# A transformer block on eight cores: V in one sweep of 512 columns, weights as halves of the contraction, keys right behind Q

## The chip, the cores and the metric

The kernel runs as one program on the 8 cores of a Trainium2 chip. Every core takes 128 of the 1,024 tokens as its own. No core waits for another: each computes the values and keys of all tokens itself. The metric is the device time of one execution, which is that of the slowest core, in microseconds (us).

## What is computed

The reference, cut to what matters (D = 1024, 1,024 tokens, chunks of 64 tokens):

```python
xn = rms_norm(x, norm_mix_g)
qa, ka, va, qb, kb, vb, gl = split(xn @ w_in)      # 512, 128, 128, 512, 512, 512, 2048 columns
gates = sigmoid(gl + gate_bias)                    # two branches of 1024
ya = sliding_window_sink_attention(qa, ka, va, sinks) @ w_up_a     # 8 heads, 2 kv heads, 2 chunks back
yb = differential_attention(qb, kb, vb, lam, subln_g) @ w_up_b     # 4 heads of 2 x 64, all tokens back
x = x + (gates[0] * ya + gates[1] * yb) @ w_out
xn2 = rms_norm(x, norm_ffn_g)
# per token and head (8 heads): scores against 2 x 128 subkeys, the best 16 of 128 x 128 experts,
# h = xn2 . u[expert], act = gelu(h) * softmax share, sum of act * v[expert]
x = x + peer_ffn(xn2, peer_wq, peer_subkeys, peer_u, peer_v)
return rms_norm(x, norm_final_g)
```

## The kernel before

**Two halves.** A list of steps, `FRONT`, takes a core from its inputs to the first experts. Another, `BACK`, fetches 128 expert rows per token (`indirect_dma_start` on GpSimd, one gather of 1 MB for each of 128 picks, 14 buffers), multiplies and adds them. Each engine walks the same lists in order and carries out the part of a step that is its own, so the lists set the order on every engine. The DMA queue (SP) has an order of its own, written out by hand.

**Precision.** The tokens `xT` (transposed, times the norm's gain) and most weights are each kept as a high part and a low rest. `three_pass` makes three products of them: high by high, high by low, low by high. The high part is a copy on ScalarE (`w_hi`, `x_hi`), the low part a subtraction on VectorE (`w_lo`, `x_lo`, the helper `minus`). A step ("split", n) does both for weight chunk n. W and U chunks are used as they came.

**Chunks.** The weights lie in device memory as 37 chunks of 1 MB, in the order of `CHUNKS`: V (values), Q (queries), SW (keys and values of the sliding window), K (keys), G (gates), U (up), O (out), W (queries of the experts). A chunk holds all 1,024 rows of 256 columns. A raw chunk has a buffer by `raw_slot`, a split one by `split_slot`. A load waits until the chunk that had its buffer before was split or used, and a split until the chunk whose split buffer it takes was used (`used_wait`).

**Stages on TensorE before:** the first value chunk for all 8 tiles of 128 tokens ("slots"; slot 0 is the core's own), the four Q chunks for slot 0, SW, then the second value chunk for all slots with the window attention's small steps between its products, then the keys of four heads in halves of 512 tokens with scores, softmax and attention between them, gates, up, merge, out, and the expert queries and scores. The first expert that VectorE finds (`first_picks`) lets GpSimd issue the first gather.

**Squares.** The norm's factor of each token comes from the rows of x (`x_raw`, steps "square", ScalarE), and is needed when values leave PSUM ("value_out") and, spread over a row by a product with ones ("spread"), for the keys.

## Time and profile before

| | |
|---|---|
| median of 3 runs | 639.03 us (635.99 to 639.41) |
| profiled execution, its own time | 633.81 us |
| its span, first to last instruction, slowest core (core 3) | 631.8 us |
| spans of the eight cores | 623.3 to 631.8 us |
| busy in the span: TensorE products, VectorE, ScalarE, GpSimd | 80%, 55%, 31%, 19% |
| moved by DMA | 182.73 MB, mean 289 GB/s |

PE is TensorE (products), DVE is VectorE, ACT is ScalarE, POOL is GpSimd, SP the engine that issues the plain loads. A number in brackets at a row's end is idle time before it and what ended it. Times in a trace are in us from the start of that core's span. All rows are of core 3 unless another is named. Lines such as L936 are lines of the kernel.

### The profile page before, as it was taken

How to read it: one execution, taken by the hardware profiler on the slowest of the kernel's cores; microseconds unless marked ns; L12 is line 12 of the kernel's file. 1: busy time of each engine (PE TensorE's matmuls, PEld its weight loads, DVE VectorE, ACT ScalarE, POOL GpSimd, SP SyncE). 2: the span in 40 equal slices, each digit the busy share in tenths (PEclk: the TensorE clock that was granted, in tenths of full speed). 3: DMA queues.
4: the chain of work that ended last, by engine and by line, in shares of the span. 5: the costliest groups of instructions: out<-in, count | busy, mean ns of one | idle time of the engine just before them, and what ended most of it. 6: DMA issues, size and time to landing. Idle time of an engine off the chain costs nothing.

```text
span 631.8 us, 6011 instructions; the slowest of 8 cores (623.3 to 631.8 us)
## 1 busy us (share of the span) xinstructions
PE 502.4 (80%) x2122; PEld 323.6 (51%) x2122; DVE 349.7 (55%) x829; ACT 196.2 (31%) x396; POOL 122.6 (19%) x133
## 2 busy tenths in 40 slices
PE   1997999999999969698668766676778567757895
PEld 1997898788998959443223322232223223323341
DVE  4944313456957455995645645565555664333344
ACT  3547952246763313241031031021120131111123
POOL 0000000000000050254322232333223223322300
PEclk9997999999999998799887788887878898787899
DMA  8988062026999689999999999999999999999994
GB/s 253 319 258 288 7 267 101 1 71 231 346 334 305 246 275 349 316 310 340 345 342 347 336 321 340 343 340 341 335 323 344 344 340 344 324 336 342 345 347 173
DMA packets 27966, 182.73 MB, mean 289 GB/s; under 512 B 3488, under 2 KB 4000, under 8 KB 7328
## 3 DMA queue, kind: packets, MB, share of 16 engines
q0 software_dynamic: 18576, 134.23, 62.1%
q1 hardware_dynamic: 9360, 48.12, 22.4%
q8 instruction: 17, 0.28, 0.2%
q14 instruction: 13, 0.11, 0.1%
HBM read 181.81 MB, written 0.52 MB: 289 GB/s over the span
## 4 chain that ended last, share of the span: by engine, by line
DMA 43%; PE 42%; DVE 7%; ACT 3%; issue 2%; another core or an unknown queue 2%; SPq 0%; POOL 0%; DVEq 0%; ACTq 0%; POOLq 0%
DMA expert_rows<-experts,expert 39%; PE banks L726 15%; PE banks L182 6%; PE banks L184 6%; PE banks L183 6%; DMA w_raw<-weights 4%; PE banks L481 3%; DVE expert_rows L1209 3%; PE banks L461 2%; PE banks L453 1%; DVE w_lo L936 1%; DVE x_gained L993 1%; ACT w_hi L736 1%; DVE xT L936 1%
## 5 line engine op out<-in xcount | busy, mean ns | idle before, releaser
L726 PE MATMUL banks<-expert_rows,diag 128*128 128x512 f32 x512 | 272.0, 693 | 97.3 <-ACT diag L911 97.3
L726 PEld LDWEIGHTS banks<-expert_rows,diag 128*128 128x128 f32 x512 | 111.0, 223 | 257.6 <-issue 133.8
L1209 DVE CUSTOM_DVE_ANT_0 expert_rows<-expert_rows,banks 128x1024 f32<-128x1024 f32 x128 | 155.4, 1220 | 152.3 <-DMA expert_rows<-experts,expert 151.9
L436 POOL DMA_INDIRECT expert_rows<-experts,expert x127 | 120.5, 949 | 477.2 <-PE banks L726 228.7
L182 PE MATMUL banks<-w_hi,xT 128*128 128x256 f32 x240 | 71.5, 298 | 18.6 <-DVE w_lo L936 18.4
L905 ACT ACTIVATE act<-hidden,rstd_sb 128x4 f32<-128x4 f32 (+2 forms) x39 | 11.6, 296 | 225.9 <-DVE hidden L1209 225.9
L936 DVE TENSOR_TENSOR w_lo<-w_raw,w_hi 128x2048 fp32r<-128x2048 f32 (+1 forms) x22 | 48.3, 2194 | 51.0 <-ACT w_hi L736 50.7
L183 PE MATMUL banks<-w_lo,xT 128*128 128x256 f32 x240 | 69.6, 290 | 0.0
L184 PE MATMUL banks<-w_hi,xT 128*128 128x256 f32 x240 | 69.5, 290 | 0.0
L911 ACT ACTIVATE diag<-ident_sb,act_w 128x128 f32<-128x128 f32 x128 | 41.9, 391 | 68.1 <-DVE act_w L1214 66.2
L182 PEld LDWEIGHTS banks<-w_hi,xT 128*128 128x128 f32 x240 | 47.7, 199 | 19.7 <-issue 13.9
L183 PEld LDWEIGHTS banks<-w_lo,xT 128*128 128x128 f32 x240 | 47.8, 199 | 0.2 <-issue 0.2
L184 PEld LDWEIGHTS banks<-w_hi,xT 128*128 128x128 f32 x240 | 47.7, 199 | 0.0
L736 ACT ACTIVATE w_hi<-w_raw 128x2048 fp32r<-128x2048 f32 (+1 forms) x22 | 40.0, 1828 | 16.2 <-DMA w_raw<-weights 13.1
L481 PE MATMUL banks<-xn2T,w_raw 128*128 128x128 f32 x256 | 33.3, 287 | 5.1 <-issue 4.3
L481 PEld LDWEIGHTS banks<-xn2T,w_raw 128*128 128x128 f32 x256 | 31.8, 203 | 5.9 <-issue 5.9
L182 PE MATMUL banks<-xT,w_hi 128*128 128x512 f32 x64 | 25.6, 401 | 0.0
L184 PE MATMUL banks<-xT,w_lo 128*128 128x512 f32 x64 | 25.0, 391 | 0.0
L183 PE MATMUL banks<-xT,w_hi 128*128 128x512 f32 x64 | 24.9, 390 | 0.0
L461 PE MATMUL banks<-w_raw,oT 128*128 128x256 f32 x64 | 14.3, 379 | 0.0
L182 PEld LDWEIGHTS banks<-xT,w_hi 128*128 128x128 f32 x64 | 12.0, 188 | 2.7 <-issue 0.4
L184 PEld LDWEIGHTS banks<-xT,w_lo 128*128 128x128 f32 x64 | 12.0, 188 | 2.6
(192 smaller groups left out, 440.7 us busy)
## 6 DMA issues: line engine op xcount, KB each, us to landing
w_raw<-weights SPq DMA_DIRECT2D x32, 1024.0 KB, 10.1
x_gained<-x_turned SPq DMA_DIRECT2D x8, 512.0 KB, 11.8
x_raw<-x_rows SPq DMA_DIRECT2D x8, 512.0 KB, 16.3
expert_rows<-experts,expert POOLq DMA_INDIRECT x127, 27.1
w_raw<-weights SPq DMA_DIRECT2D x2, 512.0 KB, 9.7
gate_bias_sb<-gate_bias SPq DMA_DIRECT2D x1, 1024.0 KB, 6.0
subkeysT<-subkeys SPq DMA_DIRECT2D x1, 1024.0 KB, 9.9
diff_tab<-diff_bias SPq DMA_DIRECT2D x1, 512.0 KB, 18.1
```

The source lines that it names most:

```text
L182: nc.tensor.matmul(out, ah, bh, start=first, stop=False)
L183: nc.tensor.matmul(out, ah, bl, start=False, stop=False)
L184: return nc.tensor.matmul(out, al, bh, start=False, stop=last)
L436: eng.indirect_dma_start(rows[j % ROWS][:, :], None, experts, bass.IndirectOffsetOnAxis(expert[:, j:j + 1], 0)).then_inc(row_in[j % ROWS], 16)
L461: last = nc.tensor.matmul(to, left[:, k, :], raw[raw_slot(n)][:, k, :], start=start and k == k0, stop=stop and k == k1 - 1)
L481: last = nc.tensor.matmul(to, raw[raw_slot(n)][:, k, i * P:(i + 1) * P], x2T[:, k, :], start=k == 0, stop=k == KT - 1)
L726: last = nc.tensor.matmul(bank[:, 2 + b, :], diag[j % DIAGS][:, :], rows[j % ROWS][:, D + b * 512:D + (b + 1) * 512], start=False, stop=j ...
L736: nc.scalar.activation(dst, src, ACT.Copy, scale=scale).then_inc(S[name], 1)
L905: nc.scalar.activation(act[:, g], hidden[:, g], ACT.Gelu, scale=rs[:, 12:13]).then_inc(S["gelued"], 1)
L911: nc.scalar.activation(diag[j % DIAGS][:, :], ident, ACT.Copy, scale=act_w[:, j:j + 1]).then_inc(S["diag_made"], 1)
L936: nc.vector.tensor_tensor(dst, src, f32(hi), ALU.subtract).then_inc(S[name], 1)
L1209: nc.vector.tensor_tensor_reduce(out=u, in0=u, in1=x_ps, scale=1.0, scalar=0.0, op0=ALU.mult, op1=ALU.add, accum_out=hidden[:, j:j + 1]).t ...
```

## The change

**Weights.** For V, Q, G, U and O a chunk is now half of the contraction (512 rows) by 512 columns, so that chunks 2i and 2i+1 together give 512 columns; `wide` lays two 256-column rows of the buffer side by side, and `half_product` runs 4 k-tiles with 512 columns moving. The size of a chunk stays 1 MB. SW, K and W stay as they were. U's halves are the two branches.

**Values.** V is one sweep: both V chunks come first, each slot has a PSUM bank of its own, and a slot's sum is begun with the first half and finished with the second. The first chunk comes in three pieces (256, 256 and 512 KB), the transposed tokens of slots 0 to 3 in halves (`X_PIECES`).

**Order.** The rows of x come right behind (a third before the third weight chunk, the rest before the fourth), and all squares are done before the sweep ends. `spread` stands ahead of Q. Keys begin right behind SW. The window attention's scores, softmax and turning stand among the first keys. In `scores` the products with rows 0 to 63 and 64 to 127 alternate (before: three of the one, then three of the other), and so do the heads in `swa_scores`. Splits 9 and 10 stand earlier. `up`, `merge` and `out` work on pairs of chunks, except that the last 512 output columns are taken as two parts of 256.

```diff
-CHUNKS = ([("V", 0), ("Q", 0), ("Q", 1), ("Q", 2), ("Q", 3), ("SW", 0), ("V", 1), ("K", 0), ("K", 1)]
+CHUNKS = ([("V", 0), ("V", 1), ("Q", 0), ("Q", 1), ("Q", 2), ("Q", 3), ("SW", 0), ("K", 0), ("K", 1)]
...
-EARLY_RAW = 3
+EARLY_RAW = [0, 1, 2, 10, 0, 1, 2, 10, 0]
...
+X_PIECES = ([(s, 0, HALF) for s in range(NEAR)] + [(s, HALF, KT) for s in range(NEAR)]
+            + [(s, 0, KT) for s in range(NEAR, SLOTS)])
+FIRST_PIECES = [(0, 1), (1, 2), (2, 4)]
...
+FRONT = [
+    ("first_high", 0), ("gain", 0), ("first_low", 0), ("low", 0), ("first_high", 1), ("first_low", 1),
...
+def wide(t, k, cols=slice(None)):
+
+    return t[:, 2 * k:2 * k + 2, :].rearrange("p i c -> p (i c)")[:, cols]
...
+            load_x(2)
             load(2)
+            eng.dma_start(ident, ident_d).then_inc(S["ident_in"], 16)
+            for s in range(3, SLOTS):
+                eng.wait_ge(S["x_lo"], x_piece(s - 3, KT) + 1)
+                load_x(s)
             load(3)
...
-            eng.wait_ge(S["x_lo"], SLOTS)
-            load_x(2)
             load(4)
             load(5)
...
+            def half_product(to, left, n, start, stop, cols=slice(None), k0=0, k1=HALF):
+
+                u, first = split_slot(n), HALF * (CHUNKS[n][1] % 2)
                 for k in range(k0, k1):
+                    last = three_pass(nc, to, left[0](first + k), left[1](first + k), wide(wh[u], k, cols),
+                                      wide(wl[u], k, cols), start and k == k0, stop and k == k1 - 1)
                 return last
...
-                            last = three_pass(nc, bank[:, 2 * m + b, :], qh[r, h, :], ql[r, h, :], kh[h % 2][r, t],
-                                              kl[h % 2][r, t], True, True)
+                        for i, (q, k) in enumerate(((qh, kh), (qh, kl), (ql, kh))):
+                            for m in range(2):
+                                r = slice(m * HD, (m + 1) * HD)
+                                last = nc.tensor.matmul(bank[:, 2 * m + b, :], q[r, h, :], k[h % 2][r, t], start=i == 0,
+                                                        stop=i == 2)
...
+                    eng.wait_ge(S["mT_lo"], 2 * late + k1 // 2)
...
-                    eng.wait_ge(S["up_sum"], c + 1)
+                    eng.wait_ge(S["up_sum"], first + 2)
```

**Where instructions now stand.** First the SP queue behind the first weight chunks. `w_raw` are weight chunks (before, in this order, the third and fourth, and behind the wait the fifth and sixth), `x_raw` rows of x. Before:

```order
L344 DMA x_raw_76<-x_rows 128x1024
L341 DMA w_raw_67<-weights 128x2048
L341 DMA w_raw_65<-weights 128x2048 [waits w_lo]
L362 DMA ident_sb<-ident 128x128
L363 DMA iota_sb<-iota 128x16
L364 DMA sink<-sinks 128x8
L365 DMA lambda_parts<-diff_lambda 128x256
L366 DMA subln_gain<-diff_subln_g 128x128
L344 DMA x_raw_77<-x_rows 128x1024 [waits x_lo]
L341 DMA w_raw_66<-weights 128x2048 [waits w_lo]
L341 DMA w_raw_67<-weights 128x2048 [waits w_lo]
L344 DMA x_raw_78<-x_rows 128x1024
```

Now, from the fourth tile of x's rows on (`w_raw_75` is the fourth weight chunk, in a buffer that is new):

```order
L358 DMA x_raw_79<-x_rows 128x1024 [waits x_lo]
L358 DMA x_raw_80<-x_rows 128x1024 [waits x_lo]
L358 DMA x_raw_81<-x_rows 128x1024 [waits x_lo]
L358 DMA x_raw_82<-x_rows 128x1024 [waits x_lo]
L358 DMA x_raw_83<-x_rows 128x1024 [waits x_lo]
L355 DMA w_raw_75<-weights 128x2048
L384 DMA iota_sb<-iota 128x16
L385 DMA sink<-sinks 128x8
L386 DMA lambda_parts<-diff_lambda 128x256
L387 DMA subln_gain<-diff_subln_g 128x128
L355 DMA w_raw_65<-weights 128x2048 [waits w_lo]
L355 DMA w_raw_66<-weights 128x2048 [waits w_lo]
```

All rows of x now stand ahead of the fourth weight chunk; the fifth and sixth no longer stand behind a wait for the last `x_lo`.

Second, TensorE from the turning of the window's keys (`k_rows`) to the window's scores (`k_swa,qT`). Before, with 48 value products between them:

```order
L184 MATMUL banks<-w_hi_50,xT 128x256
L453 MATMUL banks<-ident_sb,k_rows 128x128 x2
L182 MATMUL banks<-w_hi_50,xT 128x256
...
L184 MATMUL banks<-w_hi_50,xT 128x256
L558 MATMUL banks<-k_swa,qT 128x256 x8
L548 MATMUL banks<-rstd_diag,ones 128x512 x2
```

Now, between two halves of a head's keys:

```order
L198 MATMUL banks<-xT,w_lo_55 128x512
L466 MATMUL banks<-ident_sb,k_rows 128x128 x2
L554 MATMUL banks<-k_swa,qT 128x256 x8
L196 MATMUL banks<-xT,w_hi_51 128x512
L197 MATMUL banks<-xT,w_hi_51 128x512
```

The scores now follow the turning with nothing between.

Third, TensorE from the up products (`oT`) over the turning of the merged rows to the out products (`mergedT`). Before:

```order
L461 MATMUL banks<-w_raw_71,oT 128x256 x8
L461 MATMUL banks<-w_raw_67,oT 128x256 x8
L453 MATMUL banks<-ident_sb,merged 128x128 x2
L461 MATMUL banks<-w_raw_68,oT 128x256 x8
L453 MATMUL banks<-ident_sb,merged 128x128 x2
L461 MATMUL banks<-w_raw_65,oT 128x256 x8
L453 MATMUL banks<-ident_sb,merged 128x128 x2
L182 MATMUL banks<-w_hi_50,mergedT 128x256
```

Now:

```order
L653 MATMUL banks<-w_raw_71,oT 128x512 x4
L653 MATMUL banks<-w_raw_65,oT 128x512 x4
L653 MATMUL banks<-w_raw_68,oT 128x512 x4
L466 MATMUL banks<-ident_sb,merged 128x128 x2
L653 MATMUL banks<-w_raw_66,oT 128x512 x4
L466 MATMUL banks<-ident_sb,merged 128x128 x2
L196 MATMUL banks<-w_hi_50,mergedT 128x512
```

Before, the third turning stood between the second and the first out product; now the second turning stands right ahead of it, and turnings 3 and 4 follow as one run of four behind 12 out products.

## Rows read from the trace of the kernel before

**Rows 1.** Span and mean TensorE clock of three cores

```profile
core 0: 630.3 us, clock 0.876
core 1: 627.4 us, clock 0.883
core 3: 631.8 us, clock 0.907
```

**Rows 2.** Busy us in a stretch: PE, PEld, DVE, ACT, POOL, PEclk, DMA, GB/s

```profile
290.00:600.00 310.00, 220.57 (x400) 89.46 (x399) 164.81 (x421) 55.19 (x148) 94.61 (x100) 0.85 0.99 339
```

**Rows 3.** First gather on POOL, of cores 3, 1 and 0: start, duration

```profile
219.60 1.07 POOL L436 DMA_INDIRECT expert_rows<-experts,expert  x1 [219.15 <-DVE expert L943]
211.79 1.07 POOL L436 DMA_INDIRECT expert_rows<-experts,expert  x1 [211.34 <-DVE expert L943]
214.99 1.08 POOL L436 DMA_INDIRECT expert_rows<-experts,expert  x1 [214.54 <-DVE expert L943]
```

**Rows 4.** The chain that ended last, from 34 to 53 us

```profile
34.40 13.37 DMA w_raw<-weights
47.79 1.92 ACT w_hi L736
49.73 2.30 DVE w_lo L936
52.08 0.58 PE banks L182
```

**Rows 5.** The stretch behind that wait, columns as in rows 2

```profile
52.00:57.30 5.30, 5.22 (x24) 5.23 (x25) 2.31 (x2) 2.07 (x4) 0.00 (x0) 0.50 0.98 346
```

**Rows 6.** PE in order of time: start, duration; products 256, then 512 wide

```profile
16.63 0.28 PE L184 MATMUL banks<-w_hi,xT 128*128 128x256 f32 x1
...
32.09 0.28 PE L184 MATMUL banks<-w_hi,xT 128*128 128x256 f32 x1
...
52.08 0.58 PE L182 MATMUL banks<-w_hi,xT 128*128 128x256 f32 x1 [5.43 <-DVE w_lo L936]
...
94.97 0.39 PE L184 MATMUL banks<-xT,w_lo 128*128 128x512 f32 x1
...
98.37 0.39 PE L184 MATMUL banks<-xT,w_lo 128*128 128x512 f32 x1
```

**Rows 7.** The first PE product, and ACT's copies of weight chunks as they land

```profile
12.96 0.55 PE L182 MATMUL banks<-w_hi,xT 128*128 128x256 f32 x1 [12.96 <-DVE w_lo L936]
10.50 1.06 ACT L736 ACTIVATE w_hi<-w_raw 128x1024 fp32r<-128x1024 f32 x1 [3.80 <-DMA w_raw<-weights]
13.23 1.06 ACT L736 ACTIVATE w_hi<-w_raw 128x1024 fp32r<-128x1024 f32 x1 [1.67 <-DMA w_raw<-weights]
32.92 1.92 ACT L736 ACTIVATE w_hi<-w_raw 128x2048 fp32r<-128x2048 f32 x1 [0.88 <-DMA w_raw<-weights]
```

**Rows 8.** PE: window scores (16 records), then one head's scores

```profile
72.72 2.96 PE L558 MATMUL banks<-k_swa,qT 64*128 64x256 f32 x16
...
113.68 0.50 PE L182 MATMUL banks<-kT_hi,qT_hi 64*128 64x512 f32 x2
115.28 0.50 PE L182 MATMUL banks<-xT,w_hi 128*128 128x512 f32 x1
```

**Rows 9.** The gate stage, then up, merge and out; columns as in rows 2

```profile
149.80:184.60 34.80, 33.23 (x276) 32.13 (x277) 27.92 (x44) 22.55 (x25) 0.00 (x0) 1.00 0.98 337
184.60:212.00 27.40, 27.12 (x177) 25.14 (x176) 17.57 (x24) 12.24 (x19) 0.00 (x0) 1.00 0.98 326
```

**Rows 10.** The chain at the last turning of merged rows

```profile
200.68 0.23 PE banks L453 x2
200.93 0.39 ACT mergedT L736
201.35 0.44 DVE mergedT L936
...
201.92 0.36 PE banks L182
```

More of the change, by code:

```diff
@@ L79, in raw_loads, with x_piece @@
     return 16 * sum(raw_slot(m) == raw_slot(n) for m in range(n + 1))
-Q_BANKS = (4, 5, 0, 6)
+HALF = KT // 2
+WIDE = 2 * WC
+NEAR = SLOTS // 2
+X_PIECES = ([(s, 0, HALF) for s in range(NEAR)] + [(s, HALF, KT) for s in range(NEAR)]
+            + [(s, 0, KT) for s in range(NEAR, SLOTS)])
+FIRST_PIECES = [(0, 1), (1, 2), (2, 4)]
+def x_piece(s, k1):
+    return max(i for i, (t, _, end) in enumerate(X_PIECES) if t == s and (end == k1 or end == KT and k1 == HALF and s >= NEAR))
 RSTD_GROUPS = [slice(0, 2), slice(2, SLOTS)]
@@ L106 @@
+for _p in range(4, len(X_PIECES)):
+    FRONT += [("gain", _p)] + [("low", _p - 1)] * (_p > 4)
+FRONT += [("low", len(X_PIECES) - 1)]
+FRONT += [("first_value", 0, 0), ("first_value", 0, 1), ("first_value", 1, 0), ("first_value", 1, 1), ("first_value", 0, 2),
+          ("first_value", 1, 2)]
+FRONT += [("value", _s, 0) for _s in range(2, NEAR)] + [("value", _s, 1) for _s in range(NEAR)]
+FRONT += [("value", _s, _kh) for _s in range(NEAR, SLOTS) for _kh in range(2)]
 _O = NUMBER["O", 0]
 FRONT += [
-    ("query", 0), ("split", 3), ("query", 1), ("query_out", 0), ("split", 4), ("square", 2), ("query", 2),
@@ L388, in _ @@
             eng.wait_ge(S["k_sum"], NEAR_USED)
-            for n in range(LATE + EARLY_RAW, LATE + 6):
+            for n in range(LATE + 3, LATE + 6):
                 load(n)
@@ L668, in _ @@
                           for i in range(2)]).then_inc(S["m_turned"], 1)
-                elif step == "out_begin":
-                    out(0, *a)
                 elif step == "out":
-                    c = a[0]
-                    if c >= 2:
-                        eng.wait_ge(S["x1_added"], c - 1)
-                    out(c, 0 if c else 6, KT).then_inc(S["out_sum"], 1)
+                    c, part, k0, k1 = a
+                    n, late = NUMBER["O", c], c % 2
+                    merged_t = [lambda k, i=i: mT[:, i, k, :] for i in range(2)]
+                    eng.wait_ge(S["w_lo"], SPLIT.index(n) + 1)
+                    eng.wait_ge(S["mT_lo"], 2 * late + k1 // 2)
+                    if part is None:
+                        last = half_product(bank[:, 0, :], merged_t, n, late == 0 and k0 == 0, late == 1 and k1 == HALF, k0=k0, k1=k1)
+                        if k1 == HALF:
+                            last.then_inc(S["out_sum"], 1)
+                    else:
+                        if part == 1 and late == 0:
+                            eng.wait_ge(S["x1_added"], 2)
+                        last = half_product(bank[:, 1 - part, 0:WC], merged_t, n, late == 0, late == 1,
+                                            slice(part * WC, (part + 1) * WC))
+                        if late:
+                            last.then_inc(S["out_sum"], 1)
                 elif step == "turn_x2":
@@ L1247, in weight_chunks @@
     for kind, c in CHUNKS:
-        if kind == "Q":
-            cols = (swa_q + list(range(QB, QB + 512)))[c * WC:(c + 1) * WC]
-            m = w_in[:, cols]
-        else:
-            m, first = columns[kind]
-            m = m[:, first + c * WC:first + (c + 1) * WC]
+        if kind in "VQGUO":
+            half = slice(c % 2 * D // 2, (c % 2 + 1) * D // 2)
+            if kind == "Q":
+                m = w_in[half][:, (swa_q + list(range(QB, QB + 512)))[c // 2 * WIDE:(c // 2 + 1) * WIDE]]
+            else:
+                m, first = columns[kind]
+                m = m[half, first + c // 2 * WIDE:first + (c // 2 + 1) * WIDE]
+            chunks.append(m.reshape(HALF, P, WIDE).transpose(1, 0, 2).reshape(P, KT, WC))
+            continue
+        m, first = columns[kind]
+        m = m[:, first + c * WC:first + (c + 1) * WC]
         chunks.append(m.reshape(KT, P, WC).transpose(1, 0, 2))
```

352 lines of the change are left out of this document (156 added, 196 removed).

## Prediction

> **What bounds the kernel now.** I read the cores first. The metric is the slowest core, here core 3 with 631.8 us, and the others end up to 8 us earlier [rows 1]. Then the stretches. From 290 us on the DMA engines are busy 99% of the time at 339 GB/s, whatever the other engines do [rows 2]: the expert gathers are a block of fixed bytes that begins with the first gather. From there to the end core 3 takes 631.8 - 219.6 = 412.2 us, core 1 627.4 - 211.8 = 415.6 and core 0 630.3 - 215.0 = 415.3 [rows 1, 3]. The change touches no gather, so its worth is by how much it brings the first gather forward, on the core that then ends last.
>
> Why is core 3 8 us behind core 1 at that point (219.60 against 211.79 [rows 3])? The chain of work shows it: the fifth weight chunk (the fourth Q chunk) was issued at 34.40, behind the wait for the last low part of x, took 13.4 us to land among rows of x, then had to be copied and subtracted, and TensorE started at 52.08 [rows 4]. TensorE had stood still for 5.4 us [rows 6]. Behind the pause it ran at a granted clock of 0.50, the lower level of 1.2 GHz: 25 products in 5.3 us, 0.212 us each [rows 5], where the same product takes (32.09 - 16.63) / 129 = 0.120 us at the full clock [rows 6]. That is 5.3 x (1 - 0.120/0.212) = 2.3 us lost. 5.4 + 2.3 = 7.7, nearly all of the 7.8 between cores 3 and 1: core 1 shows what a core does without this stall.
>
> From 13 us to the first gather TensorE is otherwise the bound: in the gate stage it is busy 33.2 of 34.8 us, in up, merge and out 27.1 of 27.4 [rows 9].
>
> **The change part by part.** I set the sum on a core without the stall (core 1, first gather at 211.8).
>
> *The stall* goes, as I see it. In the new queue no weight chunk waits for the last x_lo, and all rows of x come first. In megabytes in queue order, the second piece of the first chunk (2 MB in) landed at 13.2, the third chunk (8 MB in) at 32.9 [rows 7]: 3.3 us per MB. After the change the last row of x is the 11th MB, 43 us, the fourth chunk the 12th, 46 us, the fifth and sixth 49 and 53 us. The V sweep ends at 56 (below), and no Q chunk behind the first is wanted before. Core 3: -7.7. A core without the stall: nothing.
>
> *The V sweep.* A product of 512 columns takes (98.37 - 94.97) / 15 = 0.227 us, so it saves 2 x 0.120 - 0.227 = 0.013 us against two of 256 [rows 6]. Before: first product at 12.96 [rows 7], 15 at half clock (+1.4), 384 x 0.120 = 46.0: V would be done at 60.4 if its halves stood together. After: the first piece of the chunk is 0.5 MB in instead of 1 MB, which landed at 10.5 [rows 7]. I take 7 to 8, two short steps on ScalarE and VectorE, and a first product at 9.0 (bounds 6 and 12). The next pieces come at about 9 to 12 us, so TensorE works in bits: by 16.3, when its clock is full as before, it has done 15 of its 192 wide products, where the old kernel had done the worth of 7 or 8. 16.3 + 177 x 0.227 = 56.4. -4.1 (bounds -1.5 and -5.5). VectorE's gains and low parts for the second halves keep ahead by about 1 us at the tightest point, at 22 us.
>
> *Q, G and the first 512 of out*: 336 products become 168: -168 x 0.013 = -2.2. *Up* has half as many products of twice the columns, in another precision; between nothing and the 5% of rows 6, I take nothing.
>
> The Trainium skill, "TensorE: Matmul & The Clock Gate" (Wait — 56ns, not 53.3ns?), has warm products start every N/2.4 + 2.5 ns, so a pair saves only 2.6 ns; by it all 360 pairs give 0.9 us where the rows give 4.7, and the time would be 3.8 us higher than mine. The measured spacings decide.
>
> *Scores, alternating halves of the rows.* This looks like a doubling, but it is there already: 12 products of a head run from 113.68 to 115.28, 1.60 us or about seven steps of 0.227, in pairs with one start [rows 8]. So 0. For the window's scores, four heads of one half and then four of the other, 16 records take 2.9 us, hardly overlapped [rows 8]. As pairs, eight steps of about 0.21: -1.2 (bounds 0 and -1.4).
>
> The Trainium skill, "TensorE: Matmul & The Clock Gate" (Part 3: Packing small matmuls), says that matmuls on different row groups run at once but start strictly in program order. By that, three of one half and then three of the other would meet only where the halves change, some ten steps a head, and the change would save 3.6 us over four heads. The pairs in rows 8 say otherwise.
>
> *The gate stage.* TensorE idles 34.8 - 33.2 = 1.6 us there [rows 9]. Splits 9 and 10 have moved ahead, a split costs ScalarE 1.9 and VectorE 2.3 us [rows 4], and four wide gate additions replace eight. Laid end to end by these durations, nothing is late: -1.5 (bounds 0 and -1.6).
>
> *New waits.* Turnings lose their cover. One round, turn, copy on ScalarE, subtract on VectorE, next product, costs 201.92 - 200.91 = 1.0 us of TensorE [rows 10]; without the subtraction about 0.6.
> - Window keys turned, scores next: +0.6. Four window turnings in a row with two banks: +0.6.
> - The first head's second turning now stands right ahead of its attention, and ScalarE has the next head's exponentials in front: +1.2; and one head half less between scores and first turning: +0.3.
> - Out begins right behind the second merged turning, a full round: +1.0. VectorE has a low split (2.3) ahead of the last two merges, so turnings 3 and 4 wait: +1.5. The last out chunk's low part is late: +0.6.
>
> Sum +5.8 (bounds +2 and +9, since each may overlap with another).
>
> Per core without a stall: -4.1 - 2.2 - 1.2 - 1.5 + 5.8 = -3.2, first gather at 208.6. The gathers of core 1 take 415.6, so it ends at 624.2 and becomes the last; core 3 gains 10.9 and ends near 621. The slowest core goes from 631.8 to 624.2: -7.6. The profiled execution was 633.81, 2.0 more than its span, and becomes 626.2. The median of the runs is 5.2 us above the profiled one, and I keep that: 639.0 - 7.6 = 631.4.
>
> **The rivals.**
> - *The stall only moves.* All cores share memory, and this stall was one core's bad luck with a late chunk. The new queue has chunks seven and eight behind waits for w_lo, issued when TensorE is two or three groups of products away. If one is late on some core by as much as rows 4 show, the 7.7 come back and the time is 639. For it: a lone 13.4 us landing. Against: the queue is then nearly empty. 0.15.
> - *Slower: the rows of x hold ScalarE.* ScalarE works in order, and the last square now stands ahead of the copies of all Q chunks. It has some 11 us of work behind the last row of x and 3 us of slack; each microsecond beyond 46 for that row costs one. Much now comes in pieces of 256 KB. At the rate of the first 10 us (1 MB in at 10.5 [rows 7]), twice as slow as later, the first 6 MB would take 17 us more, the row lands at 60 and TensorE waits 14: 645. The kernel becomes slower than before from a landing at 55. 0.09.
> - *The waits are not there.* ScalarE and VectorE are far from full outside the gate stage, and my +5.8 is laid out by hand. At +1: 626.6. 0.20.
> - *Alternating pays after all.* If products start strictly in order, three and three meet only at the change, ten steps a head; alternating they are six: 4 x 4 x 0.227 = 3.6 us more, 627.8. The starts and lengths of rows 8 speak against it. 0.05. It is what the section of the Trainium skill on packing, named above, leads to.
> - The forecast: 0.51.
>
> **Numbers.** 631.4. About 0.5%, 3.2 us, is what can be told from no change. Faster than 635.8: the forecast nearly whole, the third and fourth rival, 0.74. Same: the first rival and a rest, 0.16. Slower than 642.2: 0.10. The range has to hold the forecast's own (628 to 635), the waits' bounds down to 625 and most of the stall's return: 624.5 to 639.
>
> **What would show it.** Right: first product near 9 us; V done at 55 to 58; no pause of TensorE over 1 us from there to the keys on any core; wide products 0.227 apart; a head's scores still 1.6 us; window scores 1.7; first gathers within 206 to 211 on all cores, with 411 to 416 behind them. Wrong: TensorE waiting for w_lo between 56 and 80 us; ScalarE waiting for x_raw beyond 46; idle time of more than 9 us between the keys and the first gather; or gathers that take longer because all cores now begin them together.

## The result

| | before | after |
|---|---|---|
| median | 638.63 us (635.99 to 640.52, 10 runs) | 634.18 us (630.82 to 635.65, 10 runs) |
| profiled execution, its own time | 633.81 us | 635.19 us |
| its slowest core | 631.8 us (core 3) | 633.4 us (core 0) |

The ratio is 0.9935, 95% interval 0.9917 to 0.9953: 4.2 us faster, where the forecast said 7.6 (634.18 against 631.4, inside the range). The profiled execution of before was faster than each of its ten timed runs, so the two profiles may be compared stage by stage but not by their ends. In the experiments some executions, of either kernel, have a die at a lower clock and mostly take some 20 us more: the ratios and the means and counts over cores leave them out, the medians do not.

### The profile page after: what moved, and what is told of

It is laid out like the page before. It is cut to its first block, busy times and chain, and to the rows that moved or that the text cites. A ratio compares the mean times of both kernels' runs of the same rounds, so it can differ in the third digit from the quotient of the medians.

```text
span 633.4 us, 5243 instructions; the slowest of 8 cores (625.6 to 633.4 us)
## 1 busy us (share of the span) xinstructions
PE 516.3 (82%) x1730; PEld 306.5 (48%) x1730; DVE 349.3 (55%) x834; ACT 196.7 (31%) x391; POOL 121.6 (19%) x133
## 4 chain that ended last, share of the span: by engine, by line
PE 46%; DMA 41%; DVE 7%; issue 3%; ACT 2%; SPq 0%; POOL 0%; DVEq 0%; POOLq 0%; ACTq 0%
DMA expert_rows<-experts,expert 39%; PE banks L733 16%; PE banks L196 6%; PE banks L198 6%; PE banks L197 6%; PE banks L485 5%; DVE expert_rows L1210 3%; PE banks L653 2%; DMA w_raw<-weights 1%; DVE w_lo L934 1%; PE banks L466 1%; PE banks L621 1%; PE banks L602 1%; DVE scores_diff L1076 1%; ACT diag L909 1%
## 5 line engine op out<-in xcount | busy, mean ns | idle before, releaser
L733 PE MATMUL banks<-expert_rows,diag 128*128 128x512 f32 x512 | 283.9, 719 | 91.4 <-ACT diag L909 91.3
L903 ACT ACTIVATE act<-hidden,rstd_sb 128x4 f32<-128x4 f32 (+2 forms) x39 | 11.6, 296 | 221.8 <-DVE hidden L1210 221.8
L934 DVE TENSOR_TENSOR w_lo<-w_raw,w_hi 128x2048 fp32r<-128x2048 f32 (+2 forms) x23 | 48.4, 2104 | 27.6 <-ACT w_hi L743 27.4
L196 PE MATMUL banks<-w_hi,xT 128*128 128x512 f32 (+1 forms) x128 | 51.3, 401 | 11.0 <-DVE xT L934 7.9
L197 PE MATMUL banks<-w_lo,xT 128*128 128x512 f32 (+1 forms) x128 | 49.5, 387 | 0.0
L198 PE MATMUL banks<-w_hi,xT 128*128 128x512 f32 (+1 forms) x128 | 49.4, 386 | 0.0
L743 ACT ACTIVATE w_hi<-w_raw 128x2048 fp32r<-128x2048 f32 (+2 forms) x23 | 40.5, 1760 | 11.5 <-DMA w_raw<-weights 8.7
L485 PE MATMUL banks<-xn2T,w_raw 128*128 128x128 f32 x256 | 37.8, 317 | 1.8 <-issue 1.8
L485 PEld LDWEIGHTS banks<-xn2T,w_raw 128*128 128x128 f32 x256 | 37.1, 233 | 1.9 <-issue 1.9
L196 PEld LDWEIGHTS banks<-w_hi,xT 128*128 128x128 f32 x128 | 24.8, 194 | 17.2 <-DVE xT L934 8.6
L198 PEld LDWEIGHTS banks<-w_hi,xT 128*128 128x128 f32 x128 | 24.9, 195 | 4.9
L197 PEld LDWEIGHTS banks<-w_lo,xT 128*128 128x128 f32 x128 | 25.0, 195 | 4.5 <-issue 0.2
L653 PE MATMUL banks<-w_raw,oT 128*128 128x512 f32 x32 | 14.1, 592 | 0.0
```

Source lines behind the costliest of these rows:

```text
L196: nc.tensor.matmul(out, ah, bh, start=first, stop=False)
L197: nc.tensor.matmul(out, ah, bl, start=False, stop=False)
L198: return nc.tensor.matmul(out, al, bh, start=False, stop=last)
L485: last = nc.tensor.matmul(to, raw[raw_slot(n)][:, k, i * P:(i + 1) * P], x2T[:, k, :], start=k == 0, stop=k == KT - 1)
L653: last = nc.tensor.matmul(bank[:, 2 + c, :], oT[:, HALF * (c % 2) + k, :], wide(raw[raw_slot(n)], k), start=k == 0, stop=k == HALF - 1)
L733: last = nc.tensor.matmul(bank[:, 2 + b, :], diag[j % DIAGS][:, :], rows[j % ROWS][:, D + b * 512:D + (b + 1) * 512], start=False, stop=j ...
```

## The profile after

First the cores, which answer to [rows 1]: span and mean granted clock. The two slowest are a pair with a low clock; cores 0 and 1 had one in [rows 1] too, which comes back below.

```profile
core 0: 633.4 us, clock 0.875
core 1: 633.2 us, clock 0.882
core 2: 626.6 us, clock 0.898
core 3: 628.9 us, clock 0.905
```

The first gathers of cores 0, 1, 2 and 3 on POOL (start, duration), for [rows 3]:

```profile
212.13 1.07 POOL L449 DMA_INDIRECT expert_rows<-experts,expert  x1 [211.68 <-DVE expert L941]
211.39 1.07 POOL L449 DMA_INDIRECT expert_rows<-experts,expert  x1 [210.94 <-DVE expert L941]
208.68 1.07 POOL L449 DMA_INDIRECT expert_rows<-experts,expert  x1 [208.23 <-DVE expert L941]
210.04 1.07 POOL L449 DMA_INDIRECT expert_rows<-experts,expert  x1 [209.59 <-DVE expert L941]
```

Core 3 came forward by 9.6 us, core 0 by 2.9, core 1 by 0.4, core 2 (212.36 before) by 3.7. Over all eight cores the mean went from 214.5 to 210.4 and the spread from 7.8 to 3.5 us.

The start on core 2, for [rows 6, 7]: TensorE's first product, its 15th, and the one that follows on V's last (L544, the spreading of the factors).

```profile
11.55 0.80 PE L196 MATMUL banks<-w_hi,xT 128*128 128x512 f32 x1 [11.55 <-DVE xT L934]
...
16.27 0.39 PE L198 MATMUL banks<-w_hi,xT 128*128 128x512 f32 x1
16.50 0.39 PE L196 MATMUL banks<-w_hi,xT 128*128 128x512 f32 x1
...
56.62 1.88 PE L544 MATMUL banks<-rstd_diag,ones 128*128 128x512 f32 x4
```

V is done at 56.6, forecast 56.4; starts are 0.227 apart (16.27 to 16.50 rounds it). On the eight cores V ends between 56.6 and 58.8. Four cores begin near 7.6 us (7.4 to 8.0) and then wait for the second piece of the chunk until about 12; the others begin at 11.3 to 11.9. On none is the first product near the 9 us of the forecast.

The waits of TensorE on core 2 from the start to the first gather (total, times, longest), first before the change, then after:

```profile
PE banks L453 <- ACT weightsT_diff L736: 0.8, 1, 0.8
PE banks L453 <- DVE scores_diff L1091: 0.6, 1, 0.6
PE banks L713 <- ACT q2T L736: 0.5, 1, 0.5
PE banks L182 <- DVE mergedT L936: 0.3, 1, 0.3
PE banks L182 <- DVE gates L1108: 0.2, 1, 0.2
```

```profile
PE banks L196 <- DVE mergedT L934: 1.0, 1, 1.0
PE banks L466 <- DVE merged L1128: 0.8, 2, 0.6
PE banks L621 <- ACT weightsT_diff L743: 0.7, 1, 0.7
PE banks L196 <- DVE w_lo L934: 0.7, 1, 0.7
PE banks L602 <- DVE kT_lo L934: 0.7, 1, 0.7
PE banks L554 <- issue: 0.5, 1, 0.5
PE banks L720 <- ACT q2T L743: 0.5, 1, 0.5
PE banks L466 <- ACT weightsT_swa L743: 0.3, 1, 0.3
```

Without the wait for `q2T`, which both have, 1.9 us became 4.7. No core shows a wait for `w_lo` between 20 and 80 us any more.

The window scores, then the first and last pair of the first head's scores and what follows, for [rows 8]:

```profile
82.26 2.00 PE L554 MATMUL banks<-k_swa,qT 64*128 64x256 f32 x16 [0.52 <-issue]
...
112.17 0.50 PE L602 MATMUL banks<-kT_hi,qT_hi 64*128 64x512 f32 x2
...
113.44 0.40 PE L602 MATMUL banks<-kT_hi,qT_lo 64*128 64x512 f32 x2
```

The window's 16 records take 2.0 us instead of 2.9. The head's six pairs start 1.27 / 5 = 0.25 us apart, as before.

Last, what no step of the prediction had. The columns are as in [rows 2], for core 0 and then core 2, from the third out chunk to the first gather, and from there to the twelfth.

```profile
197.00:212.00 15.00, 14.14 (x104) 13.64 (x103) 6.57 (x19) 5.34 (x16) 0.00 (x0) 0.82 0.60 207
212.00:250.00 38.00, 34.90 (x233) 33.62 (x232) 21.88 (x93) 7.09 (x17) 10.63 (x11) 0.76 0.91 291
```

```profile
197.00:208.00 11.00, 9.86 (x84) 9.47 (x83) 3.94 (x13) 4.17 (x11) 0.00 (x0) 1.00 0.59 206
208.00:242.00 34.00, 30.44 (x231) 28.89 (x231) 21.36 (x95) 7.22 (x18) 10.63 (x11) 0.90 0.89 286
```

TensorE's granted clock on cores 0, 1, 4 and 5 falls at 197 us to 0.81, between the two levels of 1.2 and 2.4 GHz, and does not come back to 1.00 in the rows shown. Cores 2, 3, 6 and 7 keep 1.00 up to their first dip behind the first gather. The twelfth gather has to wait for the last W products, whose weights had its buffer, and it goes out at 250.3 on core 0 and 242.6 on core 2:

```profile
250.29 0.94 POOL L449 DMA_INDIRECT expert_rows<-experts,expert  x1 [23.16 <-PE banks L485]
```

## The experiments

Three sets, each with its own runs of the kernel before: e1 to e4 (632.25 us median), e5 to e8 (637.88) and e9 to e12 (637.66). Ratios are against these; kernels are compared with each other within a set. In the timed executions only the mean clock of each core is known, so "low cores" are cores whose mean granted clock is under 0.887: in the profiles a core that fell to 0.81 has 0.863 to 0.888, every other core 0.891 or more. A core-run is one core in one execution. Where a mean over the cores' spans or over the slowest core is given, it is over the timed executions.

### e1: the kernel before, again

No edit.

> The kernel before, unchanged, once more with a profile. The profiled execution before took 633.8 us with gathers of 411 to 416 us per core at 339 GB/s, the one after 635.2 us with gathers of 416 to 422 us at 334 GB/s. Theory A (the speed of the gathers belongs to the execution, not to the change): here the gathers of the same kernel take 414 to 421 us and the time is about 638. Theory B (the change makes the gathers longer, since all cores now begin them within 3.5 us of each other): the gathers take 411 to 416 us again. On the stall: if TensorE's wait for the fourth Q chunk is a fixed part of the kernel, one core again shows a pause of about 5 us near 47 us and begins its gathers 5 to 8 us behind the others; if it was chance, no core does.

632.53 us, ratio 0.9999 (0.9979 to 1.0019). From the first gather to the end the cores took 409.7 to 416.8 us. The gathers ran at 339 GB/s here and, in e2, with the changed kernel too (columns as in [rows 2], core 3 of this, then core 1 of e2):

```profile
290.00:600.00 310.00, 230.01 (x405) 93.27 (x406) 163.31 (x416) 54.47 (x146) 93.58 (x99) 0.82 0.99 339
```

```profile
290.00:600.00 310.00, 225.93 (x407) 91.48 (x406) 163.36 (x416) 55.20 (x147) 95.16 (x101) 0.83 0.99 339
```

The 334 GB/s of the first profile after did not come with the change: theory A. The rate goes with the set of runs. The profiles of this set (e1 to e4) show 338 to 340 GB/s with either kernel, and the kernel before has a median of 632.25 us here. The profiles of e5 to e12 show 333 to 336, all with changed kernels, and the kernel before has 637.88 and 637.66 there.

The stall recurs, on other cores: core 3 does not have it, but cores 1, 2, 5 and 6 wait 2.6 to 3.7 us for the fourth Q chunk near 47 us. (In the profile that the prediction was read from, cores 0, 4 and 7 had waits of 2.2 to 3.0 us there beside core 3's 5.4.) Core 5, its waits up to 100 us (12.4 of them the start) and the stretch behind the stall, at a clock of 0.66:

```profile
PE banks L182 <- DVE w_lo L936: 16.5, 3, 12.4
```

```profile
51.00:56.00 5.00, 5.00 (x29) 5.00 (x30) 2.29 (x1) 1.86 (x5) 0.00 (x0) 0.66 1.01 343
```

### e2: the changed kernel, again

No edit.

> The changed kernel, unchanged, once more. Theory A: its gathers stand on the same level as those of the kernel before in this set of runs, within 1 us per core (first gather to end), and the time is lower by what the first gather gained, 4 us. Theory B: the gathers are 3 to 6 us longer per core than those of the kernel before in this same set. First gathers expected at 208.5 to 212 us again, the later ones on cores whose clock falls to 0.81 before 200 us.

628.29 us, ratio 0.9929 (0.9903 to 0.9955). The mean of all cores' spans went from 626.65 (kernel before, same set) to 623.15, that of the slowest core from 630.2 to 626.3. First gathers at 209.4 to 211.5. From there to the end 411.1 to 414.0 us, but 416.0 and 417.7 on cores 0 and 1; the mean over the cores is 1.8 us above e1's. Theory A holds for the rate; a part of B may be left. It does not simply follow the clock: six cores fell to 0.81, cores 0 and 1 and cores 4 to 7, and the last four took 411.1 to 413.5.

### e3: the stall taken away in the kernel before

```diff
             eng.dma_start(g_sub[:, :], subln_g.partition_broadcast(P)).then_inc(S["small_in"], 16)
-            eng.wait_ge(S["x_lo"], SLOTS)
-            load_x(2)
             load(4)
             load(5)
+            eng.wait_ge(S["x_lo"], SLOTS)
+            load_x(2)
```

> The kernel before with one change: the fifth and sixth weight chunks are issued ahead of the wait for the last low part of x and of row block 2 of x, so no Q chunk stands behind rows. If the stall sets the time of the slowest core, as the prediction has it, TensorE no longer pauses near 47 us, the first gathers lie within 211.5 to 215 on all cores and the time falls by 3 to 5 us against the kernel before. Rival: the stall is on another core or absent in most runs and the slowest core is slow for its clock: time the same within 1 us.

632.52 us, ratio 1.0011 (0.9997 to 1.0026): nothing. The wait near 47 us is gone, and in its place seven cores wait 0.7 to 1.6 us for the turned queries and all eight 0.9 to 1.0 us for a low part. Core 0's waits up to 100 us (the 12.5 us are the start):

```profile
PE banks L182 <- DVE w_lo L936: 13.4, 2, 12.5
PE banks L453 <- ACT qT L803: 1.5, 1, 1.5
```

The first gathers come at 213.4 to 218.0, mean 214.7 against 214.3 in e1. Here the stall only moved, which was a rival for the change itself. Issuing the chunks earlier by itself gains nothing; under the whole new order, with the rows of x early, the wait is gone.

### e4: four moves to cover the new waits

```diff
-    ... ("turn_k",), ..., ("swa_scores",), ("key", 0, 1), ("swa_softmax",), ...
+    ... ("turn_k",), ..., ("key", 0, 1), ("swa_scores",), ("swa_softmax",), ...
-    ("key_low", 3, 0), ("split", 10), ("attend", 0), ("turn_w", 1, 0), ("key_out", 2, 1), ("key_low", 2, 1),
-    ("key", 3, 1), ("turn_w", 1, 1), ("key_out", 3, 1), ("key_low", 3, 1), ("scores", 2), ("attend", 1), ("split", 11), ("gate", 0),
+    ("key_low", 3, 0), ("key_out", 2, 1), ("key_low", 2, 1), ("key", 3, 1), ("attend", 0), ("split", 10), ("turn_w", 1, 0),
+    ("key_out", 3, 1), ("key_low", 3, 1), ("scores", 2), ("turn_w", 1, 1), ("split", 11), ("gate", 0), ("attend", 1),
```

and the out region as in e9.

> The changed kernel with the order of steps altered where its trace shows new waits of TensorE: a key product group between the window keys' turning and the window scores (0.52 us wait), the first head's attention behind a key group and the tenth split behind the keys (0.69 and 0.67), the first half of the out product ahead of the second merged turning and the third out chunk's low part ahead of the last merges (1.02, 0.8 and part of 0.5). If these waits cost what they show, TensorE's pauses between first product and first gather fall from 5.0 to about 1.5 us, the first gathers come 2.5 to 3.5 us earlier (about 206 on a core at full clock) and the time is 3 us below the changed kernel. Rival: the waits only move to the next step, and the first gathers stay within 1 us. Second rival: the first gathers come earlier, but the cores whose clock falls to 0.81 still end last, and the time falls by less than 1.5 us.

630.59 us, ratio 0.9980 (0.9965 to 0.9995): 2.3 us slower than the changed kernel. The waits on core 2 from 20 us to the first gather:

```profile
PE banks L196 <- DVE kT_scaled L1021: 2.5, 1, 2.5
PE banks L466 <- ACT weightsT_swa L743: 2.3, 1, 2.3
PE banks L196 <- DVE w_lo L934: 1.4, 2, 0.8
PE banks L196 <- DVE mergedT L934: 0.5, 1, 0.5
```

This is the first rival. The attention that I moved away had been the cover for the keys' scaling on VectorE (2.5 us now), and the window scores, a key group later, have their softmax late (2.3). The first gathers came at 212.2 to 214.9, on the mean 3 us later than in e2 and not 3 earlier. In the out region the waits did shrink. And no core was low in 80 core-runs, which I had not expected.

### e5: two of the moves

The out region as in e9 and

```diff
-    ("key_low", 3, 0), ("split", 10), ("attend", 0), ("turn_w", 1, 0), ("key_out", 2, 1), ("key_low", 2, 1),
+    ("key_low", 3, 0), ("attend", 0), ("turn_w", 1, 0), ("key_out", 2, 1), ("key_low", 2, 1), ("split", 10),
```

> The changed kernel with two of the four moves of e4_waits_covered: the tenth split behind the last part of key (2,1) (its wait of 0.67 us), and in the out region the third out chunk's split ahead and the first half of the out product ahead of the second merged turning's use (waits of 1.02, 0.2 and 0.6). In e4_waits_covered the out region's waits shrank from 2.3 to 1.2 us, while the other two moves made waits of 2.3 and 2.5 us. Expected here: TensorE's pauses between first product and first gather fall from 5.0 to about 3.2 us, the first gather on a core at full clock comes at 207 to 208, and the time is 1 to 2 us below the changed kernel's. Rival: the saved time is lost again where the clock falls to 0.81 about 180 us after it rose; then the time is that of the changed kernel within 0.5 us.

630.11 us, ratio 0.9878 (0.9845 to 0.9911): faster than both kernels. The pauses are 3.2 us as expected, the first gathers at 206.4 to 209.4, mean 207.4. The gain over the changed kernel, 0.9878 against 0.9935 in the other sets (some 3.6 us), is more than the 1.8 us of pauses. No core in 40 core-runs was low. The rival does not hold.

### e6: up issued twice

```diff
-                    for k in range(HALF):
+                    for k in [*range(HALF), *range(HALF)]:
                         last = nc.tensor.matmul(bank[:, 2 + c, :], oT ...
```

> The changed kernel with each of the 32 products of the up projection issued twice, the second pass starting the sum anew (same result): 13.7 us more of TensorE's work between the gate and the out product, nothing else changed. If the gathers are a block of fixed length that begins with the first gather, as the prediction has it, the first gather moves from 210 to 224 and the end by the same 13.7 us. Rival: part of the delay is made up behind the first gather, because the twelfth gather waits for the last W products and the W chunks have meanwhile landed; then the stretch from first to twelfth gather (27 to 39 us now) or the whole of the gathers gets shorter, and the end moves by 9 to 12 us.

647.38 us, ratio 1.0154 (1.0106 to 1.0202). The first gather on core 0:

```profile
223.07 1.07 POOL L449 DMA_INDIRECT expert_rows<-experts,expert  x1 [222.62 <-DVE expert L941]
```

Over the cores the mean is 223.6, 13.2 us later than in the first profile after. The mean of all cores' spans is 642.5 (three executions); the changed kernel had 628.8 in the next set, where the kernel before stood 0.4 us lower: 13.3 us, one to one within what two sets allow. The block of gathers that the sum rests on holds, and the rival (9 to 12 us) does not.

### e7: scores in the old order

```diff
-                        for i, (q, k) in enumerate(((qh, kh), (qh, kl), (ql, kh))):
-                            for m in range(2):
+                        for m in range(2):
+                            for i, (q, k) in enumerate(((qh, kh), (qh, kl), (ql, kh))):
...
-                    for h in [g + 4 * m for g in range(4) for m in range(2)]:
+                    for h in range(SWA_HEADS):
```

> The changed kernel with both kinds of scores in the order of before: three products of one half of the rows, then three of the other; window scores four heads of one half, then four of the other. If the order of before already overlapped in pairs (the prediction's reading), a head's 12 products still take 1.6 us; if products on different halves only overlap where they stand next to each other, they take 2.3 to 2.5 us. The window's eight products with their weights go from 2.0 back to 2.9 us, and the first gathers come 0.9 us later in the first case, 4 us later in the second.

One run, 635.86 us. Core 0, the window scores, then the head's scores from the first pair to the product behind the last:

```profile
82.60 2.94 PE L554 MATMUL banks<-k_swa,qT 64*128 64x256 f32 x16 [0.52 <-issue]
...
113.46 0.51 PE L602 MATMUL banks<-kT_hi,qT_hi 64*128 64x512 f32 x2
...
115.05 0.50 PE L196 MATMUL banks<-xT,w_hi 128*128 128x512 f32 x1
```

A head takes 115.05 - 113.46 = 1.59 us in the old order too, as in [rows 8]: alternating gives nothing. For the window's heads it gives 2.94 - 2.00 = 0.94. Both are as the first reading has it. The first gathers came at 210.9 on the mean against 210.4 in the first profile after: 0.4 us later, where 0.9 was expected.

### e8: the first chunk in two pieces

```diff
-FIRST_PIECES = [(0, 1), (1, 2), (2, 4)]
+FIRST_PIECES = [(0, 2), (2, 4)]
```

> The changed kernel with the first half of the first weight chunk in two pieces of 512 KB as in the kernel before, in place of 256, 256 and 512 KB (the pieces of x stay as they are). The forecast took V's end to depend on a first product at 9 us; it came at 7.1 to 11.9, depending on the core, with a wait behind it until about 12, and V ended 1.5 us later than forecast. Theory A (small pieces cost rate): the pieces land earlier as a whole, continuous work begins at 11.5 or before, V ends up to 1 us earlier. Theory B (the start is bound by the landing of the first megabyte and a half, in whatever pieces): the first product moves to 11 to 12 on all cores, V ends within 0.5 us of the changed kernel's, and the time is the same within 1 us.

Ratio 0.9984 (0.9946 to 1.0021, from four executions), about 3 us above the changed kernel's 0.9935. First products at 12.3 to 13.7, V done at 59.2 to 62.6, on the mean 60.7 against 57.3 in e2; first gathers 213.4 on the mean, 3.1 later. So the pieces are worth 3 us. Theory A is wrong in its sign. Theory B has the first product later on all cores, though by more than it said (11 to 12), and is wrong on V's end and on the time. Core 2's waits up to 100 us show what grew: a second wait of 2.0 us (the longer is the start).

```profile
PE banks L195 <- DVE xT L933: 14.3, 2, 12.3
```

### e9: the out region alone

```diff
-    ("sigmoid", 2), ("sigmoid", 3), ("split_high", _O + 1), ("up", 0), ...
-    ("split_high", _O + 2), ("up", 2), ("turn_m", 0), ("merge", 1), ("low_m", 0), ("up", 3), ("turn_m", 1), ("low_m", 1),
-    ("split_low", _O + 2), ("merge", 2), ("merge", 3), ("out", 0, None, 0, 4), ("turn_m", 2), ...
+    ("sigmoid", 2), ("sigmoid", 3), ("split_high", _O + 1), ("split_high", _O + 2), ("up", 0), ...
+    ("up", 2), ("turn_m", 0), ("merge", 1), ("split_low", _O + 2), ("low_m", 0), ("up", 3), ("turn_m", 1), ("low_m", 1),
+    ("merge", 2), ("merge", 3), ("out", 0, None, 0, 2), ("out", 0, None, 2, 4), ("turn_m", 2), ...
```

> The changed kernel with the move in the out region alone (third out chunk's split ahead of the merges, first half of the out product in two steps). In four profiles with the changed kernel's out region, two to six cores of eight fell to a granted clock of 0.81 some 4 to 10 us behind TensorE's waits of 1.02, 0.2 and 0.6 us there; in three profiles without these waits (the kernel before, e4_waits_covered, e5_two_moves) none did. Theory C (the fall to 0.81 follows from the waits in the out region): here no core falls, the mean clock of every core is 0.89 or above, first gathers lie within 207 to 209.5 on all cores, and the time is about that of e5_two_moves, 0.5 us more. Rival (it follows from elsewhere, such as the 0.67 us wait ahead of the third head's scores, or it is a matter of the execution): two or more cores fall as before.

630.13 us, ratio 0.9879 (0.9858 to 0.9900), from six executions. In the out region TensorE waits 0.5 and 0.7 us; of 1.0, 0.8 and 0.7 the 0.8 is gone and the 1.0 halved. Core 2 from 196 us to the twelfth gather, to be set beside the windows of core 0 above:

```profile
196.00:208.00 12.00, 10.85 (x93) 10.42 (x92) 4.81 (x19) 4.41 (x11) 0.25 (x1) 1.00 0.83 283
208.00:242.00 34.00, 30.32 (x227) 28.19 (x226) 21.04 (x91) 7.11 (x18) 10.42 (x11) 0.90 0.95 294
```

None of 48 core-runs is low, first gathers at 207.4 to 208.8 (mean 208.1), the twelfth at 238.9 on the mean. That is theory C.

### e10: the tenth split alone

The edit of e5 without the out region.

> The changed kernel with the tenth split moved behind key (2,1) alone; the out region is that of the changed kernel. Theory C: the wait of 0.67 us ahead of the third head's scores is gone, the waits of 1.02, 0.2 and 0.6 us in the out region stand, and pairs of cores fall to 0.81 near 196 us in most executions; the time is within 1 us of the changed kernel's. Rival: no core falls, and the time is that of e5_two_moves.

633.0 us, ratio 0.9920 (0.9897 to 0.9944): by the ratios 1.0 us below the changed kernel, by the medians 1.5, about what theory C has. But only 2 of 48 core-runs were low, which is the rival's. So the waits in the out region do not bring the fall by themselves. Core 0's waits from 130 us to 208 show the out region as it was and one more ahead of it:

```profile
PE banks L653 <- issue: 1.7, 1, 1.7
PE banks L196 <- DVE mergedT L934: 1.0, 1, 1.0
PE banks L466 <- DVE merged L1128: 0.8, 2, 0.6
PE banks L196 <- DVE w_lo L934: 0.7, 1, 0.7
```

The wait of 1.0 to 2.4 us between the first two chunks of up came on one core of each pair (0, 3, 4 and 6), so that the two cores of a pair began out 2.3 to 3.4 us apart. Nothing in the profile names what that wait is for.

### e11: the changed kernel in this set

No edit.

> The changed kernel once more, on the chip of the other three, so that they can be set against it. It takes 0.993 of the kernel before, as twice measured, and one to three pairs of cores fall to 0.81 near 196 us; these cores end 1.5 to 3 us later than the others on the mean.

634.51 us, ratio 0.9935 (0.9911 to 0.9959), 4.4 us above e9. Low: 33 of 64 core-runs; they end 2.0 us later than the others on the mean. In the profile all eight cores fell, between 195.6 and 196.6 us, and the first gathers came at 210.5, the twelfth at 245.8 on the mean. Core 2, columns as in [rows 2]:

```profile
196.00:211.00 15.00, 14.08 (x104) 13.59 (x103) 6.55 (x19) 5.19 (x14) 0.10 (x1) 0.82 0.70 243
211.00:248.00 37.00, 34.19 (x230) 32.47 (x230) 21.59 (x93) 7.01 (x17) 10.56 (x11) 0.78 0.94 298
```

### e12: a third move

```diff
-... ("out", 0, None, 2, 4), ("turn_m", 2), ("low_m", 2), ("turn_m", 3), ("low_m", 3),
+... ("out", 0, None, 2, 4), ("split_high", _O + 3), ("turn_m", 2), ("low_m", 2), ("turn_m", 3), ("low_m", 3),
+    ("split_low", _O + 3),
```

> e5_two_moves and one more: the last out chunk's copy on ScalarE goes ahead of the third and fourth merged turning, where ScalarE idles 2.6 us, and its low part on VectorE behind the last of these, where VectorE idles 2.6 us; in e5_two_moves TensorE waited 0.68 us for it. Expected: that wait is gone, nothing else moves, first gathers 0.7 us earlier than in e5_two_moves (206.7 on the mean), and the time is 0.5 to 1 us below it, about 0.987 of the kernel before. Rival: the copy holds ScalarE when the third turning wants it, and a wait of 0.5 us or more stands ahead of the second out chunk.

631.68 us, ratio 0.9906 (0.9875 to 0.9938): no better than e5, by the ratios 1.8 us worse. This is the rival, by a way I had not seen: the last out chunk lands only at 189.9, and ScalarE's copy, now in front of the turned merges, waits for it. Core 4, ScalarE and then TensorE:

```profile
189.94 1.91 ACT L744 ACTIVATE w_hi<-w_raw 128x2048 fp32r<-128x2048 f32 x1 [2.67 <-DMA w_raw<-weights]
...
192.72 0.77 PE L197 MATMUL banks<-w_hi,mergedT 128*128 128x512 f32 x1 [2.40 <-DVE mergedT L935]
```

## Why the prediction came out as it did

**What bounds the kernel.** Right in the main. The gathers are a block: 13.7 us more work ahead of them made the end 13.3 us later (e6). Their length differs between executions: 411 to 418 us in e2, 416 to 422 in the first profile after. Of that profile's first gathers five lie within the 206 to 211 that the forecast asked for, cores 0, 1 and 5 up to 1.1 us above.

**The stall.** It went, on every core of every profile of the changed kernel. That it is worth 7.7 us of the metric is not shown, and the runs speak against it. It recurs (four cores of eight in e1), so it was not one core's bad luck as the first rival had it; but repairing it alone in the old kernel moved it (e3). The rival that the stall only moves was right for that smaller edit and wrong for this change.

**The sum for a core without stall.** Forecast -3.2. Core 2 keeps the full clock up to there and had no stall before: 212.36 to 208.68, -3.7. By terms on it: the first product 1.2 us earlier, forecast 4.1 - 2.5 = 1.6; TensorE's own work up to the first gather 5.3 us shorter, forecast 2.5 + 2.2 + 1.2 = 5.9; its waits 1.9 before and 4.7 after, so +2.8, forecast 5.8 - 1.5 = +4.3. Both gains came out smaller and so did the waits, and the misses nearly cancel: that the sum is within 0.5 us is in part luck.
- *V.* Done at 56.6, though the first product came at 11.6 and not at 9.0. Unbroken work from there, with the clock full at 14.6, made up for it: 15 products by 16.3, as the sum has it. So the end was right and the way to it was not. On other cores it is up to 2.4 us later.
- *Wide products.* 0.227 us apart. The Trainium skill, "TensorE: Matmul & The Clock Gate" (Wait — 56ns, not 53.3ns?), would give 0.216; the traces of this case do not agree, before or after.
- *Scores.* 1.6 us a head in either order (e7), and 0.9 for the window where I had 1.2. The Trainium skill, "TensorE: Matmul & The Clock Gate" (Part 3: Packing small matmuls), has starts strictly in program order; the 1.59 us of the three-and-three order do not agree with the ten steps of 0.227 that the prediction drew from it.
- *Gate stage.* The 1.6 us of waits went, forecast -1.5.
- *New waits.* Window scores 0.5 (0.6), window turning 0.3 (0.6), the first head's turning none (0.3), attention 0.7 (1.2), out behind the second turning 1.0 (1.0), turnings 3 and 4 0.8 (1.5), last low part 0.7 (0.6). One more, 0.7, stands ahead of the third head's scores; none of mine is of that place.

**The step that failed: "Per core without a stall", carried to the slowest core.** It put core 1 at 208.6 and let it take the old 415.6 from there, so that the slowest core would gain 7.6. Core 1 came to 211.39. Three things are in it.

First, it gave the whole stall to the metric, as if the core that stalls were always the last. Over the timed executions the mean core gained 3.5 us (e2) and 3.3 us (e11), and the slowest 3.8 and 3.9 (630.2 to 626.3, 635.9 to 632.0): the slowest came closer to the mean by 0.3 and 0.6 us, no more. In e1 core 5 had the longest wait and began its gathers last (217.71), and core 3, without the wait, began 4.6 us earlier and ended 0.4 us later.

Second, core 1 was not an undisturbed model. In the profile before, cores 0 and 1 fell to 0.81 too, near 240 us, behind their first gather. Core 1 from there, columns as in [rows 2]:

```profile
240.00:250.00 10.00, 9.44 (x71) 9.25 (x70) 7.13 (x20) 1.94 (x7) 0.94 (x1) 0.81 0.80 285
```

These two took 415.3 and 415.6 us from the first gather to the end, the other six 411.1 to 413.8. That the fall makes this stretch longer is not shown: in e2 four of the six cores that fell were no slower there than the two that did not.

Third, the clock fell ahead of the first gather, which no step had. In 26 timed executions of the changed kernel 84 of 208 core-runs were low, and in the 25 with both kinds of core the low ones ended 1.9 us later (standard error 0.4) than the others; one of them was last in 18. The more cores are low, the longer the execution: in e2 one with none took 625.3 us and one with six 631.0, and over the three sets, each against its own mean, 0.66 us for each low core (standard error 0.19). With the 4.1 low cores of e11 that is 2.7 us (an estimate). The other way to it agrees: without the out region's waits no core is low and e9 is 4.4 us below e11; at most 1.3 of that are waits of TensorE, which leaves about 3.

Where these 3 us are lost is shown in part. The first gathers of e9 come 2.4 us before those of e11, so about 1.1 us is slower products between 197 us and the first gather. Up to the twelfth gather the fall costs more: on cores 4 to 7 it comes 32.4 us behind the first in e11, 26.8 in e9. But that delay is made up behind it, for from the first gather to the end the mean core takes 419.7 us in e11 and 419.2 in e9. The rest is that the slowest core ends further behind the mean core, 3.2 us in e11 and 2.2 in e9; by what, no row here shows.

That e9 takes 7.7 us less than the kernel before is near the 7.6 that I had forecast, but it is another kernel and another sum: the forecast had counted those waits in.

**From the profile to the median.** The 5.2 us between the two, which the forecast kept, are about the difference between the sets of runs with 338 to 340 GB/s and those with 333 to 336 (632.25 against 637.7 and 637.9 us for the kernel before). So the profile of the kernel before was probably taken at the faster rate, and the timed runs were not; no profile of that kernel at the lower rate is on record.

**Rivals.** ScalarE held by rows of x: not seen, no such wait. Waits not there: they are there, 4.7 us on core 2. Alternating pays: no (e7).

## What the runs showed that was not expected

A granted clock of 0.81 falls on pairs of cores (0 and 1, 2 and 3, and so on), both within 0.2 us in their own times, and 8.8 to 10.2 us behind the first out product. In e6 it moved with the program: first out product at 200.2 and 200.7, fall at 209.6 and 209.8. I set each pair's distance in time at the first out product (each core's own clock) against whether it fell, in the seven profiles that have the changed kernel's out region (after, e2, e6, e7, e8, e10, e11): of 16 pairs less than 0.8 us apart 13 fell, of 12 pairs further apart none. (The 0.8 was drawn after I had seen the pairs; the widest that fell was 0.73 apart, and of the three pairs under 0.8 that kept their clock one was 0.28 apart.) With the out region of e9 (e4, e5, e9) six pairs were less than 0.8 us apart and none fell. In e12, with a wait of 2.4 us there, one of two such pairs fell. So two things go together with a fall at this place: two neighbours in step, and waits of TensorE in a row among the merged turnings. The old kernel seldom has low cores (4 of 528 core-runs in the three sets); its out region waits 0.3 us, and its cores are mostly apart there. e9 takes away the waits; e10, by its odd wait, the step. The waits' part is tested by e9; the part of being in step is read from pairs as they came, and was not tried by itself. Whether the wait of 0.7 us ahead of the third head's scores, which e10 lacks as well, has a part is not tested either. The two are not the only way to it: in the profile before, cores 0 and 1 were 3.2 us apart at the first out product and fell at 239.6 and 239.8 us, another place. Why the clock falls stays open.

The Trainium skill, "TensorE: Matmul & The Clock Gate" (Seeing it yourself), names a limit of 13/16 of the clock beside the two levels, which takes a whole die at once. The level agrees with the rows (0.81). The reach does not here: in the first profile after cores 0 and 1 fell while 2 and 3 of the same die kept 1.00, and all eight had been at dense products from 17 us without a fall.

## What to carry to other kernels

Cost a new order by its waits, but ask of each move what it had been covering: two of four plausible moves here made waits of 2.3 and 2.5 us, and one put a copy in front of urgent work behind a transfer that was late. Where all cores do the same work, look at the granted clock of every core and every stage, not at its mean alone: small waits of TensorE in one place went here with a fall of the clock behind them that cost more (about 3 us) than the waits themselves (1.3). And the slowest of eight cores gains less than the core that was slow in one profile: who is last changes from execution to execution, so what one core's stall is worth is to be read from the mean core, and from the slowest over many executions.
